# Two mixed attention layers: when results are taken, where the strict mask is applied, and which norms make column statistics

**Profile.** The page is one execution under the profiler, slowest core; times in us unless marked ns, Lnnn a source line. Parts: engine busy times, 40 slices in busy tenths (PEclk is TensorE's granted clock), DMA queues, the critical chain, the costliest instruction groups (busy, mean ns, idle before and its releaser), DMA issues.

```text
span 1649.4 us, 21028 instructions
## 1 busy us (share of the span) xinstructions
PE 1570.8 (95%) x7937; PEld 1272.8 (77%) x7937; DVE 922.3 (56%) x1467; ACT 697.2 (42%) x1180; POOL 230.3 (14%) x167
## 2 busy tenths in 40 slices
PE   5998999999789899999999999989899999999998
PEld 4766888877667677888888888767677888888886
DVE  7666557576655786643434345655776543434343
ACT  4356542545353674432323234453574432323232
POOL 3000222022512222100000002122222100000001
PEclk8999999999999999999999999999999999999999
DMA  4201233322211112233323232221112233323331
GB/s 144 92 28 52 80 100 96 102 97 78 76 52 52 52 52 74 93 102 103 102 84 100 97 102 76 83 71 52 52 52 63 91 103 102 102 77 102 102 102 51
DMA packets 127270, 135.62 MB, mean 82 GB/s; under 512 B 2442, under 2 KB 120788, under 8 KB 127188
## 3 DMA queue, kind: packets, MB, share of 16 engines
q1 hardware_dynamic: 126084, 133.19, 24.7%
q0 software_dynamic: 288, 1.05, 0.2%
q10 hardware_dynamic: 816, 0.30, 0.1%
HBM read 132.43 MB, written 2.10 MB: 82 GB/s over the span
## 4 chain that ended last, share of the span: by engine, by line
PE 79%; DVE 12%; issue 4%; ACT 3%; DMA 1%; POOL 1%; SPq 0%; DVEq 0%; POOLq 0%; ACTq 0%
PE U L1405 22%; PE U L1407 22%; PE U L1406 22%; DVE W L1060 3%; PE U L1448 2%; PE U L1450 2%; PE U L1449 2%; DVE pr L938 1%; PE O L1647 1%; PE O L1631 1%; PE Z L1576 1%; PE Z L1591 1%; DVE pr L956 1%; DVE WL L888 1%; DMA raw<-in_attn_w_in 1%
## 5 line engine op out<-in xcount | busy, mean ns | idle before, releaser
L1405 PE MATMUL U<-XH,WL 128*128 128x512 f32 x976 | 386.9, 396 | 5.8 <-issue 5.1
L1407 PE MATMUL U<-XH,WH 128*128 128x512 f32 x976 | 381.4, 391 | 0.0
L1406 PE MATMUL U<-XL,WH 128*128 128x512 f32 x976 | 380.9, 390 | 0.0
L1405 PE MATMUL U<-MH,WL 128*128 128x512 f32 x848 | 339.0, 400 | 1.9 <-DVE tb L1280 1.7
L582 ACT ACTIVATE WH<-raw 128x1024 fp32r<-128x1024 f32 x246 | 257.4, 1050 | 191.7 <-PE U L1407 173.7
L1407 PE MATMUL U<-MH,WH 128*128 128x512 f32 x848 | 332.9, 393 | 0.0
L1406 PE MATMUL U<-ML,WH 128*128 128x512 f32 x848 | 332.7, 392 | 0.0
L888 DVE TENSOR_TENSOR WL<-raw,WH 128x1024 fp32r<-128x1024 f32 x210 | 269.7, 1284 | 64.9 <-ACT WH L582 54.2
L1405 PEld LDWEIGHTS U<-XH,WL 128*128 128x128 f32 x976 | 184.0, 188 | 45.4 <-issue 8.4
L1407 PEld LDWEIGHTS U<-XH,WH 128*128 128x128 f32 x976 | 183.8, 188 | 39.1
L1406 PEld LDWEIGHTS U<-XL,WH 128*128 128x128 f32 x976 | 184.2, 189 | 36.2
(11 more groups left out here) (211 smaller groups left out, 1759.5 us busy)
## 6 DMA issues: line engine op xcount, KB each, us to landing
raw<-in_w_ff SPq DMA_DIRECT2D x64, 1024.0 KB, 5.3
raw<-in_w_in SPq DMA_DIRECT2D x24, 1024.0 KB, 5.1
raw<-in_attn_w_in SPq DMA_DIRECT2D x10, 1024.0 KB, 5.2
raw<-in_pool_w_in SPq DMA_DIRECT2D x8, 1024.0 KB, 5.4
raw<-in_w_o SPq DMA_DIRECT2D x8, 1024.0 KB, 5.0
raw<-in_attn_w_out SPq DMA_DIRECT2D x4, 1024.0 KB, 5.0
raw<-in_pool_w_out SPq DMA_DIRECT2D x4, 1024.0 KB, 4.9
xin<-in_x SPq DMA_DIRECT2D x2, 1024.0 KB, 7.8
```

The costliest lines, as they stand in the source:

```text
L1405: mm(o, wl, xh, start=first, stop=False, **kw)
L1406: mm(o, wh, xl, start=False, stop=False, **kw)
L1407: return mm(o, wh, xh, start=False, stop=last, **kw)
```

**Old kernel.**

| | before |
|---|---|
| measured runs, median (lowest to highest) | 1651.09 us (1650.61 to 1651.24) |
| profiled execution, its time / span in the trace | 1651.25 / 1649.4 us |
| granted TensorE clock, mean | 0.989 |
| TensorE matmul busy | 1570.8 us (95%) |
| VectorE, ScalarE, GpSimd busy | 922.3, 697.2, 230.3 us (56%, 42%, 14%) |
| chain that ended last: TensorE, VectorE, issue, ScalarE | 79%, 12%, 4%, 3% |

**Computes.**

```python
SEQ, D_MODEL, DEPTH = 512, 1024, 2        # 8 heads of 64 (stick-breaking), 4 heads of 2 x 64 (differential)
def rmsnorm_2(x, g):
    y = x * lax.rsqrt(jnp.mean(x * x, axis=-1, keepdims=True) + EPS) * g
...
def stick_breaking_attention(q, k, v):    # per block of 128 queries
    z = jnp.einsum('bhqd,bhkd->bhqk', qblk, kh) * scale
    strict = kpos[None, :] < qp[:, None]
    log_beta = jax.nn.log_sigmoid(z)
    log_keep = jnp.where(strict, jax.nn.log_sigmoid(-z), 0.0)
    between = lax.cumsum(log_keep, axis=log_keep.ndim - 1, reverse=True) - log_keep
    w = jnp.where(strict, jnp.exp(log_beta + between), 0.0)
    return jnp.einsum('bhqk,bhkd->bhqd', w, vh)
...
def differential_attention(q, k, v, lam): # per block of 128 queries
    s = jnp.einsum('bhmqd,bhmkd->bhmqk', qblk, kh) * scale
    allowed = kchunk[None, :] <= (qp // CHUNK)[:, None]
    p = jax.nn.softmax(jnp.where(allowed, s, neg), axis=-1)
    attn = p[:, :, 0] - lam * p[:, :, 1]
    return jnp.einsum('bhqk,bhkd->bhqd', attn, vh)
...
    for l in range(DEPTH):                # second_block
        proj = rmsnorm_2(x, attn_norm[l]) @ w_in[l]
        sb_q, sb_k, sb_v, df_q, df_k, df_v = jnp.split(proj, splits, axis=-1)
        sb_out = stick_breaking_attention(...)
        df_out = rmsnorm_2(differential_attention(rope(df_q), rope(df_k), df_v, lam), subln_norm[l]) * (1 - lambda_init)
        x = x + jnp.concatenate([sb_out, df_out], -1) @ w_o[l]
        x = x + jnp.square(jax.nn.relu(rmsnorm_2(x, mlp_norm[l]) @ w_ff1[l])) @ w_ff2[l]
```

**Modification.**

- Norm statistics: 128x1 matmuls that give the statistic per token as a column are made only for norms marked `columns`; four norms (the pooling layer's, the residual's, the two MLP norms) have none now.
- The strict mask of the stick-breaking scores is no longer added on TensorE. The scan is masked by a 0/1 row factor `going_on`, and GpSimd sets the diagonal blocks of the finished weights to zero (`sb_zero`) before TensorE transposes them.
- `sb_pv` is one step in one part instead of three in three parts; the order of some ScalarE evictions in the stick-breaking slots is changed.
- In the slots up to the first w_o slot, VectorE and ScalarE take the previous slot's result inside the next slot (`finish`, `shifted`), behind its first maximum on VectorE. `df_sq` moves from the head of the next slot to the end of the slot of `df_pv`.
- The rope table `cs` lies in part of `W`.

```diff
-            at(first + 12, op="df_sq", d=d, of=out_)
+            at(first + 11, op="df_sq", d=d, of=out_)
...
-            out_ = at(first + 9, op="sb_pv", p=p, i=0)
-            for i in (1, 2):
-                at(first + 9 + i, op="sb_pv", p=p, i=i, of=out_)
+            out_ = at(first + 11, op="sb_pv", p=p, i=0)
...
# GpSimd
+            def sb_zero(st, l):
+                pool.wait_ge(sb_weights_ready, 3 * (4 * l + st["p"]) + st["i"] + 1)
+                for n in CHUNKS[st["i"]][2]:
+                    c = ZOFF[n] + P * n
+                    w = W[:, 2 * (st["p"] % 2):2 * (st["p"] % 2) + 2, c:c + P]
+                    last = g.affine_select(out=w, in_=w, compare_op=ALU.is_gt, fill=0.0, base=0,
+                                           pattern=[[0, 2], [-1, P]], channel_multiplier=1)
+                last.then_inc(sb_masked, 1)
...
-                    for ws in [plan["layer", (s - MID - 1) // 2][i] for i in POOL_LOW[(s - MID - 1) // 2]]:
-                        low_part(ws["t"] + 2)
+                    for at, ws in enumerate(plan["layer", l]):
+                        scored, turned = steps_of(ws, "sb_qk"), steps_of(ws, "sb_t")
+                        if turned and turned[0]["i"] == 2:
+                            sb_zero(last_round[l, turned[0]["p"]], l)
+                        if len(scored) == 1:
+                            sb_zero(first_round[l, scored[0]["p"]], l)
+                        if at in POOL_LOW[l]:
+                            low_part(ws["t"] + 2)
+                        if len(scored) == 1:
+                            sb_zero(second_round[l, scored[0]["p"]], l)
# ScalarE, layer_slot
+                    conv(s["t"] + 2)
                     if ts:
                         sb_evict(ts[2])
-                    conv(s["t"] + 2)
...
                     sb_evict(ts[0])
+                    sb_evict(ts[1])
                     sb_weights(second_round[l, qk[0]["p"]], l)
-                    sb_evict(ts[1])
...
+                if ts:
+                    df_evict(ts[0])
+                if before:
+                    shifted(before)
+                if ts:
+                    df_evict(ts[2])
+                if qk:
+                    df_exp(qk[0])
                 conv(s["t"] + 2)
+                for st in qk[1:]:
                     df_exp(st)
...
+                for st in steps_of(s, "df_sq"):
+                    df_squares(st, l)
+                    df_rsqrt(st, l)
# VectorE, layer_slot, differential slots
+                if df_t:
+                    df_evict(df_t[1])
+                frees_scores = at and steps_of(plan["layer", l][at - 1], "stat")
+                if frees_scores:
+                    finish_before()
+                if df_qk:
+                    df_max(df_qk[0], l)
+                if not frees_scores:
+                    finish_before()
                 if low_here:
                     conv(s["t"] + 2)
+                if df_qk:
+                    df_max(df_qk[1], l)
...
+                for st in steps_of(s, "df_sq"):
+                    df_mean(st, l)
+                    df_norm(st, l)
# TensorE
-                for n in range(NB):
+                for n in range(NB if st.get("columns") else 0):
...
-                for n in CHUNKS[i][2]:
-                    for head in range(2):
-                        last = mm(scores(st, head, n)[:, P * n:P * n + P], identb[:], mask_sb[:], start=False, stop=True, skip_group_check=True)
...
-                pe.wait_ge(sb_weights_ready, 3 * (4 * l + p) + (1, 1, 2, 2, 3)[i])
+                pe.wait_ge(sb_masked, 3 * (4 * l + p) + (1, 1, 2, 2, 3)[i])
```

**Forecast.** The prediction took TensorE, busy 95% of the span, to bound the kernel. Its terms, 8.0 + 1.9 + 10 + 3 - 5, made 18 us less, about 1633 us, range 1617 to 1648.

**Effect.** The edit hardly moved the run time (+0.21%).

The changed kernel takes 1654.02 us (median of 20 runs, 1650.15 to 1655.61); the kernel before took 1649.94 us in the same comparison (1647.60 to 1651.72). The ratio is 1.0021, 95% interval 1.0016 to 1.0027: slower by about 3.5 us. The profiled execution took 1654.89 us, its span 1651.7 us, 2.3 us above the span before.

A forecast was written before the change was run, and what follows sets the result against it.

The forecast's parts named there:

- The work that goes: Mask and column matmuls removed from TensorE's own order in the last two layers' projection slots: about 10 us less.
- the mask's 8.0 us: The 64 mask matmuls on TensorE cost 8.0 us, all expected to come off the end.
- the columns: Four norms lose four column matmuls each, at 0.12 us each: 1.9 us less.
- 10 of the 12 us at the normed head: Differential head's transpose waits 12.0 us for VectorE; starting squares and norm earlier saves some 10 us.
- 3 us at the differential transposes: Weight transposes of the differential heads wait 4.3 and 3.7 us; 3 us counted as saved.
- GpSimd's selection, charged 5 us: Stick-breaking mask selected on GpSimd between exponential and transposes: some 9 us, partly exposed, charged as 5 us lost.
- The feared 2.56 us at each of 16 boundaries: Strongest opposing case: selections behind low parts in stick-breaking slots, 41 us instead of 5, near 1669 us; slower given 0.08.

The follow-up runs named there:

- differential half alone: Kernel before, with only results taken behind the next slot's first maximum and the head norm at the end of its slot: 1652.35 us, ratio 1.0009.
- the rest alone: Kernel before, with mask matmuls replaced by GpSimd's selection, one product step, fewer column statistics, ScalarE's new order; differential slots as before: 1652.68 us, ratio 1.0009.

**Why the prediction was wrong.**

The forecast was 18 us less, about 1633 us (1617 to 1648); measured were 1654.02 us, 3.5 us more by the ratio 1.0021. The main cause: **TensorE's waits did not go. Those that the change took off came back at TensorE's next instruction that hangs on the same chain of VectorE and ScalarE, and the change's own new steps, the selection on GpSimd and the later taking of results, made waits of their own.** TensorE's busy time fell by 9.5 us, and the waits in its trace rose by 11.9 us, from 71.4 to 83.3 us. The largest movers, before and after: the transpose of the normed head 12.0 and 0, the transposes of the differential weights 8.3 and 20.4, those of the stick-breaking weights 9.8 and 15.6, and results to be taken from PSUM or added to the residual (queries, values, residual) 2.3 and 8.5 us.

Where the time is lost shows when the slots are timed in each trace, from the first product of a group's first slot to the first product behind its last, in us, the two layers together:

| slots of a layer | before | changed | differential half alone | the rest alone | changed, without the selections |
|---|---|---|---|---|---|
| first 12 (differential projections) | 211.7 | 208.7 | 211.6 | 212.4 | 208.9 |
| next 6 (first stick-breaking projections) | 95.2 | 99.1 | 99.3 | 94.9 | 99.1 |
| last 14 (other stick-breaking projections, w_o) | 245.6 | 248.8 | 244.0 | 248.6 | 244.5 |
| everything else | 1097.0 | 1095.0 | 1096.1 | 1095.6 | 1094.6 |

Each column is one execution, and two with the same work in the last 14 slots differ by 1.6 us there (245.6 and 244.0), so small differences say nothing. The 3.9 us of the next 6 slots are in every kernel that has the differential half and in none without it, 2.0 us in each layer. TensorE's waits in these slots of the first layer, 497.2 to 544.8 us before:

```profile
PE T L1657 <- DVE tb L1025: 1.5, 1, 1.5
```

And 493.9 to 543.4 us after:

```profile
PE T L1636 <- DVE W L1017: 2.1, 2, 1.4
PE U L1482 <- DVE values L1344: 1.1, 1, 1.1
```

The wait for the normed head is exchanged for two on the combined weights and one on a result of the values, which VectorE now takes behind the head norm and took ahead of it before.

**The work that goes: the mask's 8.0 us failed as a gain, the columns came off.** The forecast took about 10 us off the end for 8.0 us of mask matmuls and 1.9 us of column matmuls, because they stand in TensorE's order. The columns were undersized: 3.8 us went, since each of the 16 calls is two rows of 0.12 us. They did come off the time: at the second layer's MLP norm the second product behind the statistic's first matmul starts 1.09 us after it in place of 1.99 us, with no wait close behind, and the other three norms gain 0.8 to 1.0 us each in the same way. The mask matmuls stood in the last 14 slots of the table. With them gone and no selection in their place these slots are 1.1 us shorter (244.5 for 245.6 us), no more than two traces with the same work differ; with the selections they are 3.2 us longer. TensorE only reached its next wait sooner: without the selections it is busy 6.0 us less in these slots than before (225.4 for 231.4 us) and waits 5.4 us more, with 4.1 us for the residual and 2.6 us for results of the values, where it had not waited before. Which step of the other engines sets the pace there is not shown. The part of the change that holds both (no mask matmuls, the selection, fewer columns), run alone, took 1652.68 us, ratio 1.0009.

**10 of the 12 us at the normed head: the step that failed most.** The forecast expected 10 of the 12.0 us of waits for the normed head to come off the time. The wait went entirely, and TensorE then waited 20.4 us for the combined weights of the next head, at transposes where it had waited 8.3 us (8.0 us until earlier transposes were copied out of their bank, 0.3 us for the combined weights). With the later taking of results and the earlier head norm alone the kernel took 1652.35 us, ratio 1.0009, and the two waits were 0 and 20.0 us. The timeline of TensorE shows it. The first two columns are the start and the duration in us. Before, from a head's product with the values (L1631) past the transpose of the normed head (L1657) to the next head's weight transposes (L1605):

```profile
450.97 2.82 PE L1631 MATMUL O<-values,pt 128*128 128x128 f32 x20
...
467.65 0.66 PE L1657 MATMUL T<-ident,tb 128*128 128x128 f32 x4 [2.57 <-DVE tb L1025]
...
475.70 0.66 PE L1605 MATMUL T<-ident,W 128*128 128x128 f32 x4 [0.30 <-DVE W L1001]
```

And after (L1662, L1686, L1636):

```profile
446.75 2.39 PE L1662 MATMUL O<-values,pt 128*128 128x128 f32 x20
...
459.25 0.60 PE L1686 MATMUL T<-ident,tb 128*128 128x128 f32 x4
...
471.70 1.12 PE L1636 MATMUL T<-ident,W 128*128 128x128 f32 x4 [6.38 <-DVE W L1017]
```

The middle step comes 12.5 us behind the product in place of 16.7 us. The last comes 24.95 us behind it in place of 24.73 us. In the first layer's two other such stretches it is 19.9 us each, in place of 20.4 and 20.2 us; in the second layer 25.5, 19.9 and 19.9 us in place of 23.8, 20.4 and 20.2 us. So five of the six stretches changed by 0.5 us or less and one grew by 1.6 us, while the wait moved within them. What VectorE did ahead of those weights, after the change:

```profile
464.82 0.75 DVE L1051 SCALAR_TENSOR_TENSOR XL<-T,gain,XH 128x512 fp32r<-128x512 f32 x1 [2.96 <-ACT XH L622]
467.34 0.69 DVE L1334 SCALAR_TENSOR_TENSOR queries<-U,W 128x512 f32<-128x512 f32 x1 [1.76 <-ACT tb L735]
...
469.27 1.22 DVE L903 TENSOR_TENSOR WL<-raw,WH 128x1024 fp32r<-128x1024 f32 x1
...
470.89 1.94 DVE L1017 SCALAR_TENSOR_TENSOR W<-W,small 128x512 f32<-128x512 f32 x4
```

It waited 2.96 us for ScalarE's high part of the normed head and 1.76 us for ScalarE's row shift of the rotated queries (a step of 2.39 us), took that result, made a low weight part, and only then combined. One run bears the chain out, and a second one in part. With three of the four shift copies left out, and nothing changed on TensorE, the two longest waits (6.38 and 6.92 us) fell by 1.5 us each, the first 12 slots took 204.0 us in place of 208.7 us and the kernel 1645.66 us, ratio 0.9972. The next 6 slots stayed at 99.1 us, so the row shift is not what costs the time there. With the combination put first on VectorE, the wait for the combined weights fell from 20.4 to 7.3 us, and 8.9, 7.5 and 7.0 us came up at the result banks and the low weight part: 1661.89 us, ratio 1.0065. The waits in all rose by 2.6 us and the busy time of TensorE, with the same work, by 7.8 us, so most of that rise is not waits. The forecast priced one wait by what released it and did not ask when TensorE's next wait would end.

**3 us at the differential transposes: right for the waits that it named, wrong in sign for the place.** The 8.0 us of waits for copies out of the transposes' bank went entirely, but the same transposes then waited 20.4 us for the combined weights.

**GpSimd's selection, charged 5 us: right in mechanism, about right in size.** Leaving the selections out of the changed kernel brought the wait at these transposes from 15.6 to 8.5 us and the time to 1649.63 us, ratio 0.9997, about 4.0 us less. In the last 14 slots the difference is 4.3 us (248.8 and 244.5). The single selection was overestimated: 460 ns for both heads, where two of 282 ns were counted. Their number was underestimated: 32 were made, 14.3 us in all, where the forecast counted some 9 us. The feared 2.56 us at each of 16 boundaries, a selection behind a low part, did not come: eight waits of 15.4 us in all, the longest 3.4 us.

**What else was looked at.** TensorE's clock was granted at 0.58 and 0.57 from 470 to 478 us, that is mostly the lower of its two levels, 1.2 GHz, behind 6.38 us without a matmul. Five added matmuls in the two longest waits kept it at 1.00 through 474 us; the kernel took 1652.15 us, ratio 1.0012 (1.0003 to 1.0020). The first 12 slots of the two layers, in which these waits lie, took 210.1 us in place of 208.7 us. The clock's share is then at most small, and stays open. VectorE's scans took 81.6 us in place of 70.2 us; with ScalarE's high weight part put back behind the eviction they took 75.5 us and the kernel 1653.45 us, ratio 1.0018, and the last 14 slots 248.7 us in place of 248.8 us: not on the path. The two halves lose some 1.5 us each, and the interval of each reaches down to 1.0000, so the table says where they lose and gain and not how much of it lasts.

**What to carry to other kernels.**

Where TensorE waits for the same chain at several places of a stretch, price the stretch and not the wait: take the time from one product to the next product that hangs on the chain, and ask whether the change shortens that. TensorE work taken out of a stretch that ends in such a wait can give next to nothing back, even at 95% busy (8.0 us of mask matmuls here), while work with no wait close behind it comes off nearly in full (the columns). Work moved to another engine between two steps of the chain is charged at the wait, however idle that engine is: 14.3 us of selections on an engine that is busy 15% cost 7.1 us of waits and 4.0 us of time.

**What had not been expected of the hardware.**

VectorE's scan slows while GpSimd subtracts. In the changed kernel two 512-wide scans of one round took 4.38 us together from 593.63 us on, with GpSimd's low weight part (2.39 us) from 593.42 us on. First VectorE, then GpSimd:

```profile
593.63 4.38 DVE L1078 TENSOR_TENSOR_SCAN W<-going_on,W 128x512 f32<-128x512 f32 x2
```

```profile
593.42 2.39 POOL L485 TENSOR_TENSOR WL<-raw,WH 128x1024 fp32r<-128x1024 f32 x1 [3.70 <-issue]
```

With the low part starting at 595.33 us, in the run with ScalarE's order put back, the same two scans took 2.34 us from 594.22 us on, and the low part itself took 3.41 us:

```profile
594.22 2.34 DVE L1078 TENSOR_TENSOR_SCAN W<-going_on,W 128x512 f32<-128x512 f32 x2
```

```profile
595.33 3.41 POOL L485 TENSOR_TENSOR WL<-raw,WH 128x1024 fp32r<-128x1024 f32 x1 [5.02 <-issue]
```

Whichever began first kept its length (2.39 us the low part, 2.34 us the scans) and the other became longer. The Trainium skill, "SBUF — State Buffer", section "SBUF: two separate sides", says that a VectorE operation with two SBUF inputs and a GpSimd operation that reads SBUF take one port pair in turn, the first for its whole instruction. The trace agrees, with 2.04 us more for the scans beside a low part of 2.39 us.
